# Bf16 copies of the branch and output weights, head outputs stored in reload order, and a new order of work in the tail of a decoder block on 8 cores

### What does this kernel compute?

```python
h = rmsnorm(x, norm1_g)
proj = h @ w_in                                # 2048 -> 15872 columns
# mixer A: 24 heads, dilated windows (128,1), (512,4), (2048,16); 3 groups merged by denominators
o_a = sum_g alpha_g * banded_attention(qa_g, ka_g, va_g)       # (tokens, 1024)
# mixer B: 16 query heads, 2 key heads, window 128, sinks
o_b = banded_attention(qb, kb, vb, sinks)                      # (tokens, 2048)
merged = sigmoid(ga) * (o_a @ w_branch_a) + sigmoid(gb) * (o_b @ w_branch_b)
x = x + merged @ w_out
h2 = rmsnorm(x, norm2_g)
x = x + square(relu(h2 @ w_ff1)) @ w_ff2       # d_ff 8192
```

### Which lines change?

The 40 pairs of blocks of `w_branch_b`, `w_branch_a` and `w_out` are copied by DRAM-to-DRAM DMAs into bf16 scratch tensors, one after every fourth attention step; D and E load from there. Head outputs are stored as `[token quarter, head group, partition, head, 512]`, so that a reload reads 8 KB in a row for each partition; the heads of group A come in two DMAs instead of one. ScalarE does the squares of E behind the three h2 outputs of a quad. VectorE makes the combinations of an E or U quad in the next quad, behind its kept sums, except in quad 7. GpSimd's multiplications of the residual (`scale_up`, 32 for each p) go from U round 0 alone, up to six in a quad, to three in a quad there and two in a quad of Y round 0; the factors stay in `r2b` and are inverted in Y round 1. The gate loads of the second D's quads 0 and 1 are issued at quads 4 and 6 of the last Y instead of at quad 6 and behind its last store, and the branch heads one quad earlier.

```diff
@@ attention_stage
+            if st % 4 == 3:
+                self.add("cache", i=st // 4, n=st)
@@ build_program
-    oTd = dram("oTd", [24, 128, TOWN], BF16, "Internal")
+    oTd = dram("oTd", [4, 3, 128, 8, 512], BF16, "Internal")
+    wdc = dram("wdc", [8, 6, 128, 1024], BF16, "Internal")
+    wec = dram("wec", [8, 4, 128, 1024], BF16, "Internal")
@@ act_program
             if q.kind == "E":
                 for x in ("11", "22", "12"):
                     second_norm(q, x)
+                for x in ("11", "22", "12"):
+                    squared(q, x)
+            elif q.kind == "Y" and q.s == 1 and q.n == 4:
+                inverse_factors(q.p)
@@ kept_sums
-            if x == "t15" and q.i and quads[q.i - 1].kind == "U":
-                e.wait_ge(S["u_act"], 3 * quads[q.i - 1].ku + 2)
+            o = quads[q.i - 1]
+            if q.i and o.kind == "U":
+                if x == "t16":
+                    e.wait_ge(S["u12"], o.ku + 1)
+                else:
+                    e.wait_ge(S["u_act"], 3 * o.ku + 2)
...
@@ acc_ready
             elif q.s == 0:
-                e.wait_ge(S["vmul"], 32 * q.p + 32)
+                e.wait_ge(S["vmul"], 32 * q.p + 4 * q.n + 4)
@@ dve_program
-            kept_sums(q, "t16")
-            if prev.kind in "EU":
+            if prev.kind in "EU" and prev.n == 7:
+                kept_sums(q, "t16")
                 combine(prev, 3)
-            kept_sums(q, "t15")
+                kept_sums(q, "t15")
+            else:
+                kept_sums(q, "t16")
+                kept_sums(q, "t15")
+                if prev.kind in "EU":
+                    for x in range(4):
+                        combine(prev, x)
...
-                for x in range(3):
-                    combine(q, x)
+                if q.n == 7:
+                    for x in range(3):
+                        combine(q, x)
@@ sp_program
-            for op, i0, t in ((B11, 8, 0), (B21, 16, 0), (B22, 16, 1), (T3, 8, 1)):
...
+            for op, g, t in ((B11, 1, 0), (T3, 1, 1), (B22, 2, 1), (B21, 2, 0)):
+                eng.dma_start(out=H[:, op, :, :], in_=oTd[2 * p + t, g]).then_inc(S[f"o_in{k}"], 16)
...
-                if p == 0 and n == 4:
+                if p == 0 and n == 3:
                     for k in (6, 7):
                         e.wait_ge(S[f"y_out{k}"], 48)
                     branch_heads_in(1)
-                if p == 0 and n == 6:
-                    for k in (0, 1):
+                if p == 0 and n in (4, 6):
+                    for k in (n - 4, n - 3):
                         e.wait_ge(S[f"y_out{k}"], 48)
-                    gates_in(8)
+                    gates_in(8 + (n == 6))
...
-            if p == 0:
-                for k in (2, 3):
-                    e.wait_ge(S[f"y_out{k}"], 48)
-                gates_in(9)
@@ pool_program
-                src = {"D": w_bb, "E": w_out, "U": w_ff1, "Y": w_ff2}[q.kind][8 * q.s + q.n, x]
+                src = {"D": wdc, "E": wec, "U": w_ff1, "Y": w_ff2}[q.kind][8 * q.s + q.n, x]
+            if q.kind in "DE":
+                e.wait_ge(S["wcache"], 16 * 40)
...
+            elif it.kind == "cache":
+                e.wait_ge(S["s_mm"], 2 * it.n + 2)
+                if it.i < 16:
+                    dst, src = wdc[it.i // 2, 2 * (it.i % 2):2 * (it.i % 2) + 2], w_bb[it.i // 2, 2 * (it.i % 2):2 * (it.i % 2) + 2]
+                elif it.i < 24:
+                    dst, src = wdc[it.i - 16, 4:6], w_ba[it.i - 16]
+                else:
+                    n, x = divmod(it.i - 24, 2)
+                    dst, src = wec[n, 2 * x:2 * x + 2], w_out[n, 2 * x:2 * x + 2]
+                eng.dma_start(out=dst, in_=src).then_inc(S["wcache"], 16)
...
-                if q.kind == "U" and q.s == 0 and q.n >= 2 and nv < 32 * q.p + 32:
+                ups = 0 if q.s else {"U": 3 if q.n >= 2 else 0, "Y": 2 if q.n < 7 else 0}.get(q.kind, 0)
+                if name in ("A21", "A22", "A11")[:ups]:
                     scale_up(q.p, nv - 32 * q.p)
                     nv += 1
```

More of the change, by code:

```diff
@@ L691, in build_program @@
     acc = [A.at(f"acc{i}", [128, 2, 1024], F32, ACC + 8192 * i) for i in range(8)]
-    oA = [A.at(f"oA{p}", [128, 8, 1024], BF16, ACC + (0, 49152)[p]) for p in range(2)]
+    oA = [A.at(f"oA{p}", [128, 2, 8, 512], BF16, ACC + (0, 49152)[p]) for p in range(2)]
     gt = [[A.at(f"gt{p}{i}", [128, 2, 2, 1024], F32, ACC + (16384, 0)[p] + 16384 * i) for i in range(2)]
@@ L696, in build_program @@
     hl = [(U[:, t, 4, :], U[:, t, 5, :]) for t in range(2)]
-    vb = [rt[1][:], A.at("v1", [128, 512], F32, OWN + 55296)[:]]
     S = {}
@@ L704, in sems @@
             S[name] = es.enter_context(nc.semaphore(name))
-    sems("c_id", "c_g1", "c_gvec", "c_sink", "c_g2", "c_rtab")
+    sems("c_id", "c_g1", "c_gvec", "c_sink", "c_g2", "c_rtab", "wcache")
     for pre, n in (("x_in", 3), ("w_in", TSLOT), ("v_out", 8), ("k_out", 2), ("z_out", 6), ("o_out", NOST), ("o_in", 5),
@@ L722, in build_program @@
     sems("sig", "m_ga", "m_c", "m_gb", "m_add")
-    sems("acc_t", "acc11", "acc22", "acc12", "acc21", "h2", "sqe", "sqacc", "hl_hi", "hl_lo", "n2_sum", "n2_ln", "n2_exp")
+    sems("acc_t", "acc11", "acc22", "acc12", "acc21", "h2", "sqe", "sqacc", "hl_hi", "hl_lo", "n2_sum", "n2_ln", "n2_exp", "r2")
     sems("uc", "u_relu", "u_act", "u12", "vmul", "rmul")
@@ L991, in branch @@
             block_in(e, q, wname)
-            e.wait_ge(S["o_in0"], 16 * (q.p + 1))
+            e.wait_ge(S["o_in0"], 32 * (q.p + 1))
             if name in ("a21", "a22"):
@@ L997, in branch @@
             elif q.p:
-                e.wait_ge(S["n2_ln"], 2)
+                e.wait_ge(S["n2_ln"], 4)
             else:
@@ L1002, in branch @@
                 mm = eng.matmul(psum[b][:, :], lhsT=wblock(q, wname)[:, 128 * c:128 * c + 128],
-                                rhs=oA[q.p][:, c, 512 * t:512 * t + 512], start=c == 0, stop=c == 7)
+                                rhs=oA[q.p][:, t, c, :], start=c == 0, stop=c == 7)
             mm.then_inc(S["prod"], 1)
@@ L1161, in second_norm @@
             o, t = QUARTER[x]
-            y = ("11", "22", "12", "21").index(x)
             a = acc[area_of(q.n)][:, o, 512 * t:512 * t + 512]
@@ L1173, in second_norm, with squared @@
                            scale=g2[:, q.n + 8 * o:q.n + 8 * o + 1]).then_inc(S["h2"], 1)
+        def squared(q, x):
+            o, t = QUARTER[x]
+            y = ("11", "22", "12", "21").index(x)
+            a = acc[area_of(q.n)][:, o, 512 * t:512 * t + 512]
+            e.wait_ge(S["acc" + x], q.ka + 1)
             if q.n == 0 and y < 2:
@@ L1186, in second_norm @@
                     e.wait_ge(S["u_act"], 96)
-                    e.wait_ge(S["vmul"], 32)
                 else:
@@ L1218, in norm_factors, with inverse_factors @@
                 r = r2b[:, 512 * t:512 * t + 512]
[L1219 to L1223, removed]
+                e.wait_ge(S["n2_ln"], 4 * p + t + 1)
+                eng.activation(out=r, in_=r, func=AF.Exp).then_inc(S["n2_exp"], 1)
+        def inverse_factors(p):
+            e.wait_ge(S["vmul"], 32 * p + 32)
+            e.wait_ge(S["n2_exp"], 2 * p + 2)
+            eng.activation(out=r2b[:], in_=r2b[:], func=AF.Ln).then_inc(S["n2_ln"], 2)
+            e.wait_ge(S["n2_ln"], 4 * p + 4)
+            eng.activation(out=r2b[:], in_=r2b[:], func=AF.Exp, scale=-1.0).then_inc(S["r2"], 1)
         sigmoids(0)
@@ L1234, in act_program @@
                 second_norm(prev, "21")
+                squared(prev, "21")
             elif q.i and prev.kind == "U":
@@ L1414, in kept_sums @@
                     e.wait_ge(S["g_mm"], NG)
-            if x == "t15" and q.i and quads[q.i - 1].kind == "U":
-                e.wait_ge(S["u_act"], 3 * quads[q.i - 1].ku + 2)
+            o = quads[q.i - 1]
[4 more added lines that the diff above has]
+                    e.wait_ge(S["u_act"], 3 * o.ku + 2)
+            elif q.i and o.kind == "D":
+                e.wait_ge(S["m_gb"], 4 * o.kd + (3 if x == "t16" else 1))
+            elif q.i:
+                e.wait_ge(S["acc_t"], 3 * o.ka + (2 if x == "t16" else 1))
             eng.tensor_tensor(out=(t16 if x == "t16" else t15)[:], in0=bank(q, 1 if x == "t16" else 2),
@@ L1446, in combine @@
                     e.wait_ge(S["u_act"], 3 * q.ku + 3)
-                    if q.s == 0 and q.n >= 6:
-                        e.wait_ge(S["vmul"], 32 * q.p + 16)
                 else:
@@ L1605, in dve_program @@
                 acc_sum(q, "12")
-                if q.kind == "E":
+                if q.kind == "E" and q.n == 7:
                     for x in range(3):
                         combine(q, x)
-                elif q.s == 3 and q.p == 0 and 3 <= q.n < 7:
+                elif q.kind == "Y" and q.s == 3 and q.p == 0 and 3 <= q.n < 7:
                     head_comb(e, eng, 1, q.n - 3)
@@ L1685, in heads_in @@
         def heads_in(p):
-            t0 = 1024 * p
-            for op, i0, t in ((B11, 8, 0), (B21, 16, 0), (B22, 16, 1), (T3, 8, 1)):
```

(28 more changed lines are left out.)

### What does the profiler show before the change?

One profiled execution on the slowest core, in us unless ns is written; L12 is line 12 of the kernel. 1 busy time (PEld: TensorE's weight loads), 2 busy tenths in 40 slices (PEclk: granted clock), 3 DMA queues, 4 the chain that ended last, 5 costly groups with the idle time before them and its releaser, 6 DMA issues.

```text
span 4557.9 us, 68624 instructions; the slowest of 8 cores (4518.6 to 4557.9 us)
## 1 busy us (share of the span) xinstructions
PE 4345.1 (95%) x22135; PEld 2084.4 (46%) x22578; DVE 2788.8 (61%) x3674; ACT 1540.1 (34%) x2622; POOL 737.5 (16%) x1116
## 2 busy tenths in 40 slices
PE   6999999999999999999998889999997988999999
PEld 3544445454455555555543334444443433444444
DVE  3446661011666666666636787666675788766667
ACT  4434440024455555655511231202111133021120
POOL 0000000000000000000011343111133145111114
PEclk9999999999999999999999999999998999999999
DMA  8652223433344444434389745565689864555557
GB/s 205 168 112 56 52 67 63 96 77 73 71 107 100 99 106 96 110 96 101 66 196 173 141 74 84 86 90 85 89 157 172 173 149 69 89 85 89 87 88 143
DMA packets 264744, 483.29 MB, mean 106 GB/s; under 512 B 98000, under 2 KB 118480, under 8 KB 258128
## 3 DMA queue, kind: packets, MB, share of 16 engines
q0 software_dynamic: 124864, 274.79, 37.7%
q1 hardware_dynamic: 139536, 204.10, 16.0%
HBM read 618.65 MB, written 101.32 MB: 158 GB/s over the span
## 4 chain that ended last, share of the span: by engine, by line
PE 84%; DMA 6%; DVE 4%; issue 3%; ACT 2%; DVEq 0%; POOL 0%; SPq 0%; ACTq 0%; POOLq 0%
PE bank L984 34%; PE bank L891 23%; PE bank L877 11%; PE bank L908 10%; DMA gt<-gz 4%; PE bank L925 2%; PE bank L899 2%; PE bank L937 1%; DVE tw L792 1%; DMA xt<-xe 1%; PE bank L1002 1%; DMA tw<-w_ff 1%; PE bank L855 1%; DMA tw<-w_out 1%; DVE acc L1550 0%
## 5 line engine op out<-in xcount | busy, mean ns | idle before, releaser
L984 PE MATMUL bank<-H,tw 128*128 128x512 bf16 x4392 | 990.9, 383 | 93.3 <-DVE t L1417 67.3
L984 PE MATMUL bank<-U,tw 128*128 128x512 bf16 x4389 | 973.9, 380 | 38.7 <-DVE acc L1550 24.1
L891 PE MATMUL bank<-hO,w 128*128 128x512 bf16 x3881 | 901.5, 379 | 4.6
L984 PEld LDWEIGHTS bank<-H,tw 128*128 128x128 bf16 x4480 | 439.6, 99 | 637.1 <-issue 126.8
L984 PEld LDWEIGHTS bank<-U,tw 128*128 128x128 bf16 x4480 | 436.4, 98 | 571.9 <-issue 55.4
L891 PEld LDWEIGHTS bank<-hO,w 128*128 128x128 bf16 x3968 | 381.2, 98 | 428.4 <-issue 2.4
L792 DVE TENSOR_TENSOR tw<-tw,tw 128x1024 bf16<-128x1024 bf16 x640 | 501.4, 783 | 59.9 <-DMA tw<-w_out 10.4
L908 PE MATMUL bank<-hO,w 128*128 128x512 bf16 x2009 | 475.9, 380 | 4.1
L1801 POOL DMA_DIRECT2D tw<-w_ff x512 | 274.1, 536 | 1113.1 <-PE bank L984 1101.3
L1314 DVE SCALAR_TENSOR_TENSOR kst<-bank,gvec,rb 128x512 bf16<-128x512 f32 (+1 forms) x154 | 293.2, 1904 | 261.1 <-ACT rb L1070 261.1
L1417 DVE TENSOR_TENSOR t<-bank,s 128x512 f32<-128x512 f32 x320 | 219.1, 689 | 284.3 <-PE bank L984 201.8
(11 more groups left out here) (126 smaller groups left out, 4349.2 us busy)
## 6 DMA issues: line engine op xcount, KB each, us to landing
tw<-w_ff POOLq DMA_DIRECT2D x512, 256.0 KB, 5.3
w<-w_in POOLq DMA_DIRECT2D x115, 512.0 KB, 7.7
xt<-xe SPq DMA_DIRECT2D x32, 1024.0 KB, 6.6
gz<-zst POOLq DMA_DIRECT2D x128, 256.0 KB, 4.0
gt<-gz SPq DMA_DIRECT2D x32, 1024.0 KB, 18.1
vn_a<-vst SPq DMA_DIRECT2D x138, 128.0 KB, 2.0
tw<-w_bb POOLq DMA_DIRECT2D x64, 256.0 KB, 8.8
acc<-xT SPq DMA_DIRECT2D x16, 1024.0 KB, 30.6
```

Of the source, the lines that this page charges most:

```text
L891: mm = eng.matmul(psum[job.bank][:, 0:job.ncols], lhsT=wt[:, 128 * c:128 * c + 128], rhs=rhs, start=c == 0, stop=c == NCH - 1)
L984: mm = eng.matmul(psum[3 * (q.i % 2) + r][:, :], lhsT=wblock(q, wname)[:, 128 * c:128 * c + 128], rhs=src[:, op, c, :], start=first and c ...
```

### What were the times without the change?

| what | value |
|---|---|
| time, median of 3 runs | 4544.53 us (4543.97 to 4550.02) |
| the profiled execution: its time, its span | 4559.74 us, 4557.9 us (core 4; the others 4518.6 to 4550.7) |
| PE, DVE, ACT, POOL busy | 95%, 61%, 34%, 16% |
| chain that ended last | PE 84%, DMA 6%, DVE 4%, issue 3% |
| attention, 1300 to 1800 us, core 4 | PE busy 495.3 of 500 us, DMA share 0.43 |
| second D's beginning, 3450 to 3500 us, core 4 | PE busy 20.9 of 50 us, granted clock 0.69, DMA share 0.85 |
| second D, 3550 to 3600 us, core 4 | PE busy 48.6 of 50 us, clock 1.00, DMA share 0.93 |
| U and Y, 2950 to 3100 us, core 4 | PE busy 149.3 of 150 us, clock 1.00, DMA share 0.60 |
| DMA gt<-gz, H<-oTd, tw<-w_bb: median to landing | 18.1, 15.9, 8.8 us |

### What did the forecast say?

TensorE was taken to bound the kernel, so only idle time could be won: 27 + 8 + 14 + 4 + 4 + 11 - 3 = 65 us, from 4544.5 to about 4480 us. Range 4458 to 4508 us.

### Faster or slower?

Slower: a run takes 0.55% more time than it did.

| | before | changed |
|---|---|---|
| device time, median | 4547.3 us | 4573.6 us |
| ratio, 95% interval | | 1.0055 (1.0035 to 1.0075) |
| profiled execution: span; other cores | 4557.9; 4518.6 to 4550.7 us | 4571.9; 4560.3 to 4569.5 us |
| PE waits on DVE, acc sums and U sums, slowest core | 24.1 and 8.9 us | 53.6 and 38.1 us |

Slower by 0.55%, about 26 us. In some executions, whatever the kernel, one die or both run at a lower granted clock; every time and ratio here is of executions without it, and where a profile was not of such a one, the rows are of cores and stretches without it.

The account below looks back on a forecast made before the run.

Parts of the forecast that it names:

- TensorE bounds the kernel and only idle time can be won: In attention and the U and Y quads TensorE is busy 99%; only about 110 us of waits can be won.
- The second D's gates issued earlier: 27 us: At the second D, quad 1's gate load (35.5 us) issued about 1.5 quads earlier wins 27 us of TensorE's 28.0.
- The first D: 8 us: Same chain costs 17.2 us at the first D; longer head rows and weights in half the bytes win 8 us.
- Deferring the combinations gives back 14 us of acc waits: Acc sum waits, 24.1 us, come from VectorE's combinations ahead of hand-overs; deferring them wins about 14 us.
- w_out waits vanish and h2 waits shrink: 8 us: Waits for w_out vanish (4 us); those for h2 and the combinations behind it shrink (4 us).
- Spreading the multiplications gives 11 us: Mostly in E and U round 0, where GpSimd's scaling runs beside VectorE: spreading it wins perhaps 11 us.
- 3 us for copies in attention and for multiplications beside Y: Cost of 40 more 1 MB DMAs in attention and of scaling beside Y: 3 us for both.
- copies that hold TensorE up: Rival: copies ahead of gate stores in GpSimd's queue each hold TensorE 2.5 us, losing 100 us; chance of slower 0.04.

### Why was the prediction wrong?

Forecast: 65 us faster, by winning back waits around D, E and the first U round. Measured: 0.55% slower (26 us). The main cause: in U and Y round 0 GpSimd's multiplications of the residual run at the moment at which VectorE, right behind its kept sums, works on operands that both lie in SBUF, and hold it up. With the multiplications cut to 16 columns and nothing else changed the kernel took 4477 us instead of 4574; with them only moved behind the last weight load of each quad, 4477 us too. VectorE is busy for 2788.8 us in the kernels before and after alike, so by that sum it is not held up for longer; it is held up where TensorE waits for what comes next. The change made both halves of it: it moved the combinations behind the kept sums in U, and it moved 14 multiplications of each pass into Y round 0, where the acc additions stand at that place.

Point by point:

- *TensorE bounds the kernel and only idle time can be won.* Held. U and Y rounds without multiplications kept their time within 0.4 us each.
- *The second D's gates issued earlier: 27 us.* The chain from the gate load by way of ScalarE to TensorE was right, and the wait of 28.0 us is gone. The load was misread: that of 35.5 us brings the gates of quad 0, not of quad 1. On core 4 it is issued at 3449.3 us, and ScalarE waits for it ahead of the first snapshot of the second D, at 3490.2; quad 1's gates are issued at 3467.2 and hold ScalarE for 4 us. The sum does not suffer, as both loads were moved. These are rows of the kernel before, core 4:

```profile
3449.25 0.92 SPq L1701 DMA_DIRECT2D gt<-gz  x2
3467.18 2.02 SPq L1701 DMA_DIRECT2D gt<-gz  x2
3485.26 1.28 ACT L1157 ACT_TABLE_LOAD   x1 [43.75 <-DMA gt<-gz]
3494.69 3.71 ACT L1157 ACTIVATE gt<-gt 128x2048 f32<-128x2048 f32 x2 [3.96 <-DMA gt<-gz]
```

  On core 4, from which the term was taken, the last Y and second D fell from 294.5 to 270.0 us, 24.5 us; the median core gained 12.1, as its wait had been smaller (17.5 to 28.5 us by core). Something was also given back, which the forecast put at nothing: between 3386 and 3470 us of the changed kernel TensorE on core 4 waits 6.5 us for loads of `w_ff`, beside the earlier gate loads, against 1.8 us before; that the gate loads cause it no run shows. Part of the gain belongs to the copies: without them the median is 275.6.
- *The first D: 8 us.* Too small: 18.3 us on the median core, 23 on core 4. With f32 loads put back this stage took 173.9 us instead of 157.1, so the halved weight bytes bring 17 of it; for the new head layout 1 to 2 us are left.
- *Deferring the combinations gives back 14 us of acc waits.* This is the step that failed worst. With the combinations back in their quad the kernel took 4505 us (one execution) instead of 4574: deferring them cost 69 us (read in the second pass: 23 in U round 0, 9 in E, 2 in Y round 0; so twice 34). The waits for acc sums rose from 24.1 to 53.6 us (slowest core of each kernel). The forecast looked at the order on VectorE alone, combinations behind the hand-overs, and did not ask what GpSimd does at the new place. In the kernel before, its multiplications in U round 0 met mostly weight sums (1274 ns in the mean on core 6 instead of 0.69 us), where they cost less, though not nothing: U round 0 took 115 and 118 us there, and 96 and 98 with multiplications late in the quad and combinations in their own.
- *w_out waits vanish and h2 waits shrink: 8 us.* E as a whole did not gain, it went from 115.5 and 113.5 to 116.5 and 116.2 us. The waits for `w_out` (4.9 us) are gone, and without the copies E takes 2 to 3 us more, so the first half of the term holds in kind; the deferral took it back. TensorE's wait for h2 was 5.9 us where it had been 4.8, that for the combinations behind it 0.5 where it had been 3.6: 2 us less together, not 4.
- *Spreading the multiplications gives 11 us.* Its sign depends on the place. Spread as in the change they cost 20 and 22 us in Y round 0; put back into U round 0 alone, beside the deferred combinations, they cost 23 us more there (148 us against 125), and the kernel took 4581 us. Spreading saves U what it costs Y. With the combinations in their own quad it is the same: U and Y round 0 of the second pass together take 215.2 us with the multiplications spread and 213.1 in the kernel before. Spread and late in the quad, they cost 0 to 2 us in each of the four rounds against multiplications cut to 16 columns.
- *3 us for copies in attention and for multiplications beside Y.* The copies cost nothing: the first D begins at 2357 us with and without them, and without them the kernel took 4623 us instead of 4574. That 4574 lies near the 4580 us which the forecast gave for copies that hold TensorE up is chance. The multiplications beside Y cost 42 us; that half of the term had no working behind it, and did not ask which of VectorE's operations is held there, and who waits for it.

The trace before already held the warning: weight sums of 1274 ns in the first U round 0 where they take 0.69 us elsewhere, and `U<-U` (892 ns) and `x<-t` (1409 ns against 693) stretched beside GpSimd's 1.28 us. Kernel before, core 6:

```profile
L792 DVE TENSOR_TENSOR tw<-tw,tw 128x1024 bf16<-128x1024 bf16 x32 | 40.8, 1274 | 1.7
```

The Trainium skill says the same (SBUF — State Buffer, section "Who interferes with whom"): VectorE's second SBUF input comes through a read interface that GpSimd shares, so an instruction with two SBUF inputs contends with a GpSimd instruction that reads SBUF, and one with a single SBUF input, outside the two-port modes, does not. The traces agree: `acc<-acc,t` 1833 ns with the multiplications beside it against 689 without; `t<-bank,s`, with one operand in PSUM, 0.69 us each beside GpSimd's additions in E.

What stays open: how much of the 9 us of each E is order and how much collision with GpSimd's additions (the trace points to the collision, no run parts them); what the earlier gate loads cost beside the last weight loads of Y; and what squares behind the hand-overs bring by themselves (with them, with the copies and with the combinations in their own quad E takes 107 us, before the change 115.5 and 113.5; 2 to 3 of that are the copies'). Two of the times on which the cause rests (4477 with 16 columns, 4505 with the combinations in their quad) are of one execution each; the one with the multiplications late is of two.

### What carries over to other kernels?

When work is put off to a later place in an engine's order, look at what every other engine does at that place, above all GpSimd: if VectorE's operations there read two SBUF operands, each GpSimd operation that reads SBUF can add its full length to the chain, here 1.28 us. Hang GpSimd's elementwise work on an event behind which VectorE reads PSUM or does work with slack; here moving 64 multiplications by half a quad, with no other edit, was worth 97 us. A share of idle time on an engine (VectorE 61% busy) says nothing of whether its next few operations can bear a delay.

### What did the runs show of the hardware that was not expected?

- Which engine is held does not follow from the recorded starts alone. In the changed kernel's U and Y rounds 0 GpSimd was never the one that waited: core 6's 64 multiplications take 1276 to 1282 ns, even where the VectorE operation had started 0.33 us earlier (2696.35 against 2696.68 us). It is not so everywhere: with the multiplications late and the combinations in their own quad, on core 0 in the first U round 0, three multiplications take 4.38 us instead of 3.84, while `x<-t` takes 1.07 instead of 0.69. The Trainium skill says that whichever starts first holds the shared pair for the whole instruction (SBUF — State Buffer, section "SBUF: two separate sides"); by the starts recorded in the first of these cases, VectorE was held though it had started first.

```profile
2664.88 4.38 POOL L1841 TENSOR_TENSOR acc<-acc,r2b 128x512 f32<-128x512 f32 x3
2665.66 1.07 DVE L1619 SCALAR_TENSOR_TENSOR x<-t 128x512 bf16<-128x512 f32 x1
```

- A held VectorE operation can be held over more than one GpSimd operation. The combination of 0.42 us that began at 2696.35 ended at 2700.08, behind two multiplications, though 0.55 us lay between them in which GpSimd only issued a load; the one ahead of it (2694.48, 1.94 us) did end in such a gap, and what parts the two cases is not known. With six multiplications in a quad a combination took 4.9 us in the mean.
- A multiplication of 16 columns still takes 430 ns on GpSimd (1279 ns for 512).
- The DRAM-to-DRAM copies, forty in all of 1 MB each with a cast, on the GpSimd queue, go with a DMA share between 1300 and 1800 us of 0.58 on core 6, against 0.40 before, and attention is no longer for it: the first D begins at 2357.2 us with them and at 2357.4 without.
